# A weight tile multiplied in two passes: all products of its high part, then those of its low part

### Which function is being tuned?

```python
# first block, each of 2 layers
p = h @ w_in                                   # 1024 -> 2560, x and context
... attention, Fourier mixing, pooling ...
x_new = x + gate * ((y * silu(g)) @ w_out)     # 1024 -> 1024
# second block, each of 2 layers
proj = h @ w_in                                # 1024 -> 4096
... retention and HGRN2 recurrences ...
x = x + g1 * (merged @ w_out)                  # 1024 -> 1024
a = h @ w_gate; v = h @ w_val                  # 1024 -> 2816 each
x = x + g2 * ((silu(conv(a)) * v) @ w_down)    # 2816 -> 1024
```

### What was edited?

All blocks of a tile first take their two products with the high weights, and then their one product with the low weights. TensorE waits for the high part (`weight_rounded`) ahead of the first pass and for the low part (`split`) ahead of the second. `ready` is called ahead of each block of the first pass, and `after` after every third product, as before. The stages' first tiles that go through `multiply_staggered`, and the first two tiles of the first block's output projections, which call `multiply_rows` themselves, stay as they are.

```diff
+def multiply_part(k, u, p, ready=None, after=None):
+
+    t, tensor = k.tiles[u], k.nc.tensor
+    _, hi, lo = k.buffers[u]
+    bank, first, count = t.parts[p]
+    tensor.wait_ge(k.sem.weight_rounded, u + 1)
+    if k.bank_free[u][p]:
+        tensor.wait_ge(*k.bank_free[u][p])
+    n = 0
+    for w, x in ((hi, t.pair), (lo, t.pair[:1])):
+        if w is lo:
+            tensor.wait_ge(*k.split[u])
+        for q in range(t.k):
+            if ready and w is hi:
+                ready(q)
+            for rows in x:
+                n += 1
+                last = tensor.matmul(k.ps[:, bank, 0:count], w[:, q * P:(q + 1) * P], rows[q][:, first:first + count],
+                                     start=(n == 1), stop=(n == 3 * t.k))
+                if n == 3 * t.k:
+                    last.then_inc(k.part_done[u][p][0], 1)
+                if after and n % 3 == 0:
+                    after(n // 3 - 1)
+
+
 def multiply_tile(k, u, ready=None, after=None):
     for p in range(len(k.tiles[u].parts)):
-        multiply_rows(k, u, p, range(k.tiles[u].k), ready, after)
+        multiply_part(k, u, p, ready, after)
...
@@ first_tensor
-            multiply_rows(k, u, p, range(KT), None, side)
+            multiply_part(k, u, p, None, side)
```

### Where does the old version spend its time?

One profiled execution on the slowest core, in us unless ns is written; L12 is line 12 of the kernel. 1 busy time (PEld: TensorE's weight loads), 2 busy tenths in 40 slices (PEclk: granted clock), 3 DMA queues, 4 the chain that ended last, 5 costly groups with the idle time before them and its releaser, 6 DMA issues.

```text
span 2228.9 us, 26228 instructions
## 1 busy us (share of the span) xinstructions
PE 2121.3 (95%) x10540; PEld 1730.0 (78%) x10540; DVE 1349.4 (61%) x1784; ACT 799.6 (36%) x1133; POOL 307.4 (14%) x248
## 2 busy tenths in 40 slices
PE   6999999988999898999999999999999998999998
PEld 1778877875777776888877888887888887888886
DVE  5567677464666766684376644655585476643554
ACT  2446655323566534223323322222413333322231
POOL 0211002331111244000042000002100042000000
PEclk9999999998999999999999999999999999999999
DMA  7422221224322245533234534532634233433332
GB/s 280 132 63 70 67 72 52 76 67 135 95 67 74 85 117 154 154 112 114 58 104 130 154 104 123 170 109 80 189 114 123 67 95 105 141 107 92 95 103 77
DMA packets 313736, 240.89 MB, mean 108 GB/s; under 512 B 6928, under 2 KB 289936, under 8 KB 312976
## 3 DMA queue, kind: packets, MB, share of 16 engines
q1 hardware_dynamic: 294464, 169.48, 25.8%
q0 software_dynamic: 18432, 67.12, 9.8%
q10 hardware_dynamic: 720, 2.62, 0.4%
HBM read 237.10 MB, written 2.10 MB: 107 GB/s over the span
## 4 chain that ended last, share of the span: by engine, by line
PE 82%; DVE 6%; ACT 5%; issue 3%; DMA 1%; POOL 1%; SPq 0%; DVEq 0%; ACTq 0%; POOLq 0%
PE ps L573 64%; PE ps L2046 2%; PE ps L1109 1%; ACT a_p L1375 1%; PE ps L1141 1%; PE ps L995 1%; PE ps L1764 1%; PE ps L1114 1%; DMA first_mod<-in_w_mod_first 1%; PE ps L2027 1%; PE ps L1152 1%; DMA w_raw_first<-in_w_in 1%; PE ps L2124 1%; PE ps L1046 1%; PE ps L2113 1%
## 5 line engine op out<-in xcount | busy, mean ns | idle before, releaser
L573 PE MATMUL ps<-h_second_hi,w_hi_second 128*128 128x512 f32 x1216 | 490.0, 403 | 15.3 <-DVE h_second_lo L822 14.3
L573 PE MATMUL ps<-h_second_hi,w_lo_second 128*128 128x512 f32 x1216 | 477.0, 392 | 0.0
L573 PE MATMUL ps<-h_second_lo,w_hi_second 128*128 128x512 f32 x1216 | 476.8, 392 | 0.0
L573 PEld LDWEIGHTS ps<-h_second_hi,w_hi_second 128*128 128x128 f32 x1216 | 230.2, 189 | 73.2 <-issue 15.2
L573 PEld LDWEIGHTS ps<-h_second_hi,w_lo_second 128*128 128x128 f32 x1216 | 230.2, 189 | 49.1
L573 PEld LDWEIGHTS ps<-h_second_lo,w_hi_second 128*128 128x128 f32 x1216 | 230.7, 190 | 47.4 <-issue 1.9
L573 PE MATMUL ps<-h_hi,w_hi_first 128*128 128x512 f32 (+1 forms) x640 | 245.1, 383 | 14.7 <-POOL h_lo L861 4.8
L556 DVE TENSOR_TENSOR w_lo_second<-w_raw_second,w_hi_second 128x1024 fp32r<-128x1024 f32 x136 | 166.1, 1221 | 110.9 <-ACT w_hi_second L536 110.8
L573 PE MATMUL ps<-h_hi,w_lo_first 128*128 128x512 f32 (+1 forms) x640 | 225.7, 353 | 0.0
L573 PE MATMUL ps<-h_lo,w_hi_first 128*128 128x512 f32 (+1 forms) x640 | 225.4, 352 | 0.0
L536 ACT ACTIVATE w_hi_second<-w_raw_second 128x1024 fp32r<-128x1024 f32 x168 | 176.1, 1050 | 110.4 <-PE ps L573 110.4
(11 more groups left out here) (280 smaller groups left out, 3545.6 us busy)
## 6 DMA issues: line engine op xcount, KB each, us to landing
w_raw_second<-in_w_in SPq DMA_DIRECT2D x64, 512.0 KB, 4.3
w_raw_first<-in_w_in SPq DMA_DIRECT2D x48, 512.0 KB, 3.8
mod_w_mixer<-in_ada_w_turned POOLq DMA_DIRECT2D x46, 512.0 KB, 4.0
w_raw_second<-in_w_gate SPq DMA_DIRECT2D x44, 512.0 KB, 4.0
w_raw_second<-in_w_val SPq DMA_DIRECT2D x44, 512.0 KB, 4.8
w_raw_down<-in_w_down SPq DMA_DIRECT2D x32, 704.0 KB, 4.7
mod_w_ffn<-in_ada_w_turned POOLq DMA_DIRECT2D x32, 512.0 KB, 4.1
mod_w_in<-in_w_mod_turned POOLq DMA_DIRECT2D x28, 512.0 KB, 3.9
```

Of the source, the lines that this page charges most:

```text
L573: last = tensor.matmul(k.ps[:, bank, 0:count], w[:, cut], x[q][:, first:first + count], start=(q == 0 and n == 0), stop=(q == t.k - 1 and ...
```

### What were the times without the change?

| | before |
|---|---|
| time, median of 3 runs (lowest to highest) | 2236.26 us (2235.42 to 2240.86) |
| the profiled execution: its time, its span | 2230.16 us, 2228.9 us |
| TensorE (PE): busy, share of span, matmuls | 2121.3 us, 95%, 10540 |
| weight loads (PEld): busy, share, count | 1730.0 us, 78%, 10540 |
| VectorE (DVE) busy | 1349.4 us, 61% |
| ScalarE (ACT) busy | 799.6 us, 36% |
| GpSimd (POOL) busy | 307.4 us, 14% |
| mean granted TensorE clock | 0.981 |
| share of line 573 (the products of weight tiles) in the chain that ended last | 64% |

### What happened to the run time?

Run time stayed within half a per cent, down by 0.22%.

| | before | after |
|---|---|---|
| median (lowest to highest), 20 runs each | 2240.30 us (2232.74 to 2243.25) | 2233.38 us (2228.84 to 2239.31) |
| the profiled execution: span, mean granted clock | 2228.9 us, 0.981 | 2231.5 us, 0.977 |

The ratio of after to before is 0.9978, with a 95% interval of 0.9969 to 0.9986: the change makes the kernel 0.22% faster, 4.9 us (3.1 to 6.9 us). The two medians differ by 6.9 us, the upper end of that interval; the means of the 20 runs, 2239.2 and 2234.1 us, by 5.1 us.

What follows compares the result with a forecast made beforehand. TensorE, busy for 95% of the span, was taken to set the time, so only its stalls could be won back. The sum was 2236.3 - 9.0 + 0.3, about 2227.5 us, between 2221 and 2236 us.

Steps and rivals of the forecast that it cites:

- the first layer's term: First block's output projection, first layer: low-part waits of 2.5 us in 3 times vanish, less 0.22 us each.
- the larger one: First block's output projection, second layer: low-part waits of 8.7 us in 7 times vanish, less 0.22 us each.
- all on the path: First block's output projections: all 9.0 us won shorten the path, since the normalisation behind each waits for its last product.
- a met wait in the middle of an accumulation: All 260 tiles: strongest rival, 0.1 us each costs 26 us, ending near 2253 us; slower was given 0.09.
- the feed-forward would not stall on its activations: Feed-forward's second product: activations wanted after 4.5 us instead of 6.8, last remainder written in time, so no stall.
- a loss of 0.3 us: Second block's output projections: 0.3 us taken off the gain because their rows of activations come later.

### Why the prediction had the direction right and the gain too large

The prediction was 2227.5 us, 9 us faster than before, because TensorE's waits for the low part of the weights, 8.7 us in the second layer's output projection and 2.5 us in the first's, would vanish and all of that would shorten the path. The kernel became 4.9 us faster (0.22%, 0.14 to 0.31%). The time of 2233.38 us lies inside the range that was given, 2221 to 2236 us; but that range reached from 15 us of gain to almost none, and its base of 2236.3 us came from three runs, where twenty gave 2240.30, so this says little for the sum. The direction came mainly from the first layer's term, the smaller of the two; the larger one gave nothing.

**Main cause.** The new order gains only where the wait for the low part was the last thing that held a stage, and that was the first layer's output projection of the first block. It went from 57.2 to 54.5 us in the trace, and took 54.5 us in each of the four kernels that use two passes there, while the kernels with the old order there took 57.2 us in three traces and, with a second buffer for the loads beside the products, 55.3. All of these were at a clock of 0.99 or more. Two passes in the first block's output projections alone gave the same ratio as the whole change, 0.9978. With two passes in the first layer's alone the kernel took 0.9990 of before (0.9976 to 1.0004), so for this one stage the gain is shown by the traces and not by the kernel's time.

**The step that failed: "all on the path" in the second layer.** The sum took 7.2 us of waits off that stage (8.7 less 0.22 for each of seven), since "the normalisation behind each projection waits for its last product". The stage went from 45.2 to 46.6 us instead. It has a second limit close behind the first. Modulation weights for the second block are loaded in chunks, by GpSimd beside the products, through a single buffer: a load of 4.88 us, a sum of 1.29 us on VectorE, and the next load, 6.71 us a turn against 5.59 us of products per tile; GpSimd's split comes behind the next load in its program. Before the change a loop through split, products, bank read and chunk sum took 6.65 us per tile. When the products no longer waited for the split, the chunk loop held the middle of the stage instead, and the split came so late that even the second pass waited for it, 5.3 us in 3 times. With a second buffer the same new order took 41.9 us in this stage, not 46.6, and the kernel came to 0.9964 of before (0.9950 to 0.9978). With two passes in this layer alone and one buffer the kernel took 1.0013 of before (0.9997 to 1.0028).

The reason given failed too; none of the rows named for it shows it, and the trace of before shows otherwise: the normalisation behind this stage waited 2.6 us for VectorE's square and sum, not for the last product. That product began at 851.87, but VectorE read its bank only at 853.85, because a square from 845.14 on took 6.47 us beside three splits. So the last and longest of the waits, 2.5 of the 8.7 us, ahead of the products from 846.41 on, was off the path from the start.

**What had been overlooked in the rows of before.** The wait was booked on the split, and the split takes 2.4 us, so it seemed that the split was slow. The prediction also took the rounding from 818.34 to 819.40 for that of the tile that starts at 819.79. That tile's split ran from 817.35 to 819.74, and its rounding was over at 814.27 (a start of 813.21 and 1.06 us); the one at 818.34 is the next tile's. So the split had not been waiting for the rounding. GpSimd issued a chunk load at 816.76, after 4.41 us of waiting for the chunk sum, and split only then. The next tile shows the same: its rounding was over at 819.40, but the split began only at 823.24, behind a chunk load at 822.65 that waited for the chunk sum. The old order with a second buffer settles it: 1.8 us of waits in place of 8.7, 39.2 us for the stage in place of 45.2, and 0.9960 of the time before (0.9947 to 0.9974). One more buffer without any change of order gave 9.0 us, against 4.9 us for the change, with intervals that overlap.

**The first layer, sized a little low.** There 1.8 us were expected (2.5 us in 3 waits, less 0.22 for each) and the stage lost 2.7 us, from 57.17 to 54.49. Each tile has two parts there, 8.43 us of products (446.49 to 454.92 in the trace of after), so the chunk loop, 7.78 us a turn (445.72 to 453.50), stays below it.

**Small terms.** That a met wait in the middle of an accumulation does not break the stream held: 16 products, the wait and the next pass run at 0.23 us a product. That the feed-forward would not stall on its activations held too. For the second block's output projections a loss of 0.3 us had been allowed; in the traces these and the input projections of that block gained 0.5 us in each layer, 1.0 in all (301.24 and 301.25 us from the first product of the input projection to the last read of the output projection, where two passes in the first block's output projections alone left 301.76 and 301.77), as their waits for the low part (2.4 us of weight loads before) are gone; with two passes everywhere but in the first block's output projections the kernel measured 0.9995 of before (0.9983 to 1.0007), so this gain was seen only in the traces.

**What stays open.** The stages sum to 2.7 - 0.8 + 1.0 = 2.9 us (0.8 is the mean loss of the second layer's stage, 46.16 us in three traces of the new order with one buffer against 45.33 in three of the old). The measured 4.9 us has an interval that begins at 3.1 us. Whether the rest is chance or lies in the granted clock, which differs from one execution to the next, was not settled. Nor do the parts add up by their points: two passes in the first layer alone came out 2.2 us faster and in the second layer alone 2.9 us slower, in both together 4.9 us faster; intervals of some 3 us either way allow this. The 0.8 us itself goes with the clock: in all three traces of the new order with one buffer the granted clock fell near the end of the stage, behind an idle time of TensorE of 2.2 to 2.8 us, and eight products took 0.6 to 1.4 us more than elsewhere. Since one trace of the old order kept its clock through an idle time of 2.59 us, and another lost it behind 1.85 us, whether the new order brings that fall about is open. The last chunk load of that stage took 6.90 us and not 4.88; why was not tried.

### What carries over to other kernels?

A wait names the instruction that ended it; before counting it as a gain, follow that instruction back to what released it, and its releaser too. Here the split was named, and a single buffer of a side job on the same engine was the cause. Then work out the period of every other loop through the stage: what is won is the distance to the next of them (6.65 to 6.71 us per tile, nothing), not the length of the waits. And look at what the end of the stage waits for: here it was a square on VectorE, not the last product.

### What did the runs show of the hardware?

VectorE's square of a 128x512 tile takes 0.69 us alone and 3.15 to 3.18 us where GpSimd's split of 2.4 us falls beside it: in the trace of after the square began at 826.73 and took 3.15, beside a split from 826.92 to 829.32. The split keeps its 2.4 us, and the square ends 0.56 us behind it: the 0.19 us before the split and the 0.56 behind it make up about the square's 0.69, as if it had stood still in between. The square of 6.47 us in the trace of before fits this too: it ends at 851.61, 0.56 us behind the last of three splits. With a second chunk buffer, this made VectorE the limit of the new order at 5.92 us a tile, where the old order, whose split fell beside other additions (2.78 us instead of 0.69), ran at 5.57 (822.73 to 839.44 in three turns).

The Trainium skill, "SBUF — State Buffer", section "Who interferes with whom", states that a VectorE instruction with two inputs in SBUF contends with a GpSimd instruction that reads SBUF. The trace agrees: the square and the sum have two such inputs, and lose 2.1 to 2.5 us, about the split's own 2.4. The section also states that the order of issue decides which of two such instructions blocks the other. By the recorded starts the square was first here, by 0.19 us, and still was the one that took longer, so in this the trace differs, as far as GpSimd's recorded starts can be trusted.
